# One layer of attention, state model and gated MLP on eight cores: modulation on TensorE, and the state model ahead of attention

**Profiler page.** The page is one execution under the profiler, slowest core; times in us unless marked ns, Lnnn a source line. Parts: engine busy times, 40 slices in busy tenths (PEclk is TensorE's granted clock), DMA queues, the critical chain, the costliest instruction groups (busy, mean ns, idle before and its releaser), DMA issues.

```text
span 488.0 us, 6754 instructions; the slowest of 8 cores (480.8 to 488.0 us)
## 1 busy us (share of the span) xinstructions
PE 384.2 (79%) x2449; PEld 263.6 (54%) x2449; DVE 328.1 (67%) x678; ACT 151.2 (31%) x342; POOL 263.8 (54%) x347
## 2 busy tenths in 40 slices
PE   1479288799969994099988405877989999999996
PEld 0135187688848662076577304862536766666731
DVE  6687599998989899964875999998233223322221
ACT  2564234340023400023467202631211243333320
POOL 0299799999989999989989993010100000000000
PEclk9869779788868886578899855998899999999999
DMA  8999396099990578045702001678999999999200
GB/s 219 299 338 327 67 281 242 9 309 320 291 257 32 173 261 256 0 147 167 246 3 49 8 0 28 134 206 242 304 332 342 342 340 343 330 316 336 101 0 21
DMA packets 22226, 97.85 MB, mean 201 GB/s; under 512 B 3600, under 2 KB 8560, under 8 KB 12082
## 3 DMA queue, kind: packets, MB, share of 16 engines
q1 hardware_dynamic: 21250, 95.73, 62.5%
q10 hardware_dynamic: 944, 1.70, 0.9%
HBM read 95.09 MB, written 2.33 MB: 200 GB/s over the span
## 4 chain that ended last, share of the span: by engine, by line
PE 41%; DVE 11%; DMA 3%; issue 2%; SPq 1%; ACT 0%; DVEq 0%
PE ps L1587 26%; DVE W L1475 4%; PE ps L1944 4%; PE ps L1927 2%; DMA kf_scratch<-Kf 2%; PE ps L1799 2%; PE ps L1755 2%; PE ps L1744 2%; DVE W L1091 1%; DVE tmpB L1091 1%; PE ps L1862 1%; DVE tmpA L1091 1%; DVE smx L1380 1%; PE ps L1872 1%; PE ps L1818 1%
## 5 line engine op out<-in xcount | busy, mean ns | idle before, releaser
L1587 PE MATMUL ps<-ring,h2T 128*67 128x256 f32 x352 | 79.5, 379 | 0.0
L1099 DVE SCALAR_TENSOR_TENSOR cv<-ps,VEC,cv 128x64 f32<-128x64 f32 x88 | 23.0, 282 | 59.9 <-ACT cv L1064 58.3
L1587 PEld LDWEIGHTS ps<-ring,h2T 128*67 128x67 f32 x352 | 47.3, 139 | 23.8
L1196 DVE SCALAR_TENSOR_TENSOR ring<-ring,c_row 128x1024 f32<-128x1024 f32 x32 | 42.6, 1348 | 2.2 <-DMA ring<-in_panels 1.6
L1587 PE MATMUL ps<-ring,hoT 128*66 128x256 f32 (+1 forms) x160 | 41.1, 426 | 0.0
L1587 PE MATMUL ps<-ring,cs 128*2 128x256 f32 x80 | 23.6, 466 | 21.2 <-DMA ring<-in_panels 21.2
L659 POOL TENSOR_TENSOR E<-E,zp 128x256 f32<-128x256 f32 (+5 forms) x56 | 36.7, 656 | 4.4
L1799 PE MATMUL ps<-CP,SBD 128*10 128x128 f32 x256 | 11.6, 331 | 30.5 <-DVE SBD L1091 26.0
L659 POOL TENSOR_TENSOR pt<-E,zp 128x256 f32<-128x256 f32 (+5 forms) x56 | 34.0, 606 | 0.0
L1587 PEld LDWEIGHTS ps<-ring,hoT 128*66 128x66 f32 x160 | 25.6, 161 | 14.3 <-issue 0.9
L786 POOL TENSOR_TENSOR gdiag<-ident,modb 128x1024 f32<-128x1024 f32 x2 | 3.8, 1904 | 47.9 <-PE ps L1872 24.1
(11 more groups left out here) (282 smaller groups left out, 972.2 us busy)
## 6 DMA issues: line engine op xcount, KB each, us to landing
ring<-in_panels SPq DMA_DIRECT2D x79, 1024.0 KB, 14.3
xall<-in_x SPq DMA_DIRECT2D x1, 2048.0 KB, 15.1
TTm<-kf_scratch SPq DMA_DIRECT2D x32, 64.0 KB, 2.7
u_scratch<-ust ACTq DMA_DIRECT2D x6, 256.0 KB, 9.9
ring<-in_panels SPq DMA_DIRECT2D x2, 768.0 KB, 11.9
ustage<-u_scratch SPq DMA_DIRECT2D x8, 192.0 KB, 3.8
ring<-in_panels SPq DMA_DIRECT2D x2, 576.0 KB, 8.8
xall<-in_ctx SPq DMA_DIRECT2D x1, 1024.0 KB, 19.7
```

Source lines behind the costliest of these rows:

```text
L1099: return V_.scalar_tensor_tensor(out=o_, in0=x_, scalar=s, in1=y_, op0=op0, op1=op1)
L1196: ins = V_.scalar_tensor_tensor(out=w[:, i, :] if last else vjunk[:, :], in0=w[:, i, :], scalar=1.0, in1=c_[:, :], op0=ALU.mult, op1=ALU.m ...
L1587: ins = pe.matmul(out_, w_, x_, start=(first and i == 0), stop=(last and i == len(wx) - 1))
```

**Timings so far.**

| | us |
|---|---|
| time, median of 3 runs | 487.22 |
| lowest and highest of the runs | 487.02, 493.56 |
| span of the profiled execution, slowest core | 488.0 |
| spans of the eight cores | 480.8 to 488.0 |
| busy: TensorE, DVE, ACT, GpSimd | 384.2, 328.1, 151.2, 263.8 |
| TensorE busy, granted clock in 0 to 350 us | 19.35 to 25 of 25 us in most windows, 1.47 in 275 to 300; clock 0.52 to 1.00 |
| TensorE busy, granted clock in 350 to 475 us | 123.8 of 125, clock 1.00 |
| bytes moved by DMA, mean rate | 97.85 MB, 201 GB/s |

**Computes.**

```python
mod = jax.nn.silu(c) @ p["w_mod"] + p["b_mod"]            # 1024 -> 6144, for the latents
mod_ctx = jax.nn.silu(c_ctx) @ p["w_mod"] + p["b_mod"]    # the same for the context
h  = modulate(rmsnorm(x, norm1_g), sh1, sc1)              # 512 tokens x 1024
hc = modulate(rmsnorm(ctx, norm1_g), csh1, csc1)          # 256 tokens x 1024
cq, ckv, kr, u, gl = split(h @ p["w_in"])                 # 384, 256, 32, 512, 2048 columns
k, v = mla_kv(ckv, kr)                                    # 8 heads, norm and rotary
a_l = latent_attention(q_l, k_l, v_l, k_c, v_c) @ p["w_o_attn"]
xs_f, xs_b = s5_states(u, p, ...)                         # complex diagonal scans, both directions
s_l = ssm_glu(s5_readout(u, xs_f, xs_b, p), p["w_glu"])
x = x + g1 * ((sigmoid(ga) * a_l + sigmoid(gs) * s_l) @ p["w_out"])
x = x + g2 * conv_ffn(modulate(rmsnorm(x, norm2_g), sh2, sc2), p)   # 2816 hidden
```

**Change tried.** All 24 modulation panels are multiplied on TensorE. The condition vectors lie in 32 stationary columns (two of them not zero), and the eight parts of the sum go to four column groups of one PSUM bank, which a second small product adds up. The products over all tokens are plain float32 products without high and low parts. The state model's four blocks come before attention, mixed with the first four gate panels and the query products; DVE makes all BP and CP tables, GpSimd all E tables. All blocks use two long scans. ACT copies the values out, and the norms of the keys are summed in two long reductions. The SBUF layout and the order of the panels are new.

```diff
-STREAM = ["mod1", "mod1", "mod1v", "mod1v", ..., "ckv", "kr", "u"] + ["mod2"] * 2 + ["u"] + ["mod2"] * 9 \
-    + ["cq"] * 2 + ["ukv"] + ["uq"] * 2 + ["gate"] * 3 + ["mod2", "gate"] * 3 + ["gate", "mod2", "gate", "mod2"] \
+STREAM = ["ckv", "kr"] + ["mod1"] * N_MOD1 + ["u"] * 2 + ["mod1"] * (N_MOD - N_MOD1) + ["cq"] * 2 + ["gate"] * 2 + ["uq"] * 2 \
+    + ["gate"] * 2 + ["ukv"] + ["gate"] * 4 + ["wo"] * 2 + ["glu"] * 4 + ["wout"] * 4 + ["up"] * KF + ["down"] * (KF // 2)
...
 # TensorE
-            def mod1_products(p):
...
-                product(bank[6 + p % 2][0:2, 0:256], [(cs[:, k, :], w[:, k, :]) for k in range(KD)]).then_inc(mod1_pe, 1)
+            def mod_products(i):
+                loaded(pe, MODS[i])
+                if i:
+                    pe.wait_ge(mrow_ready, i)
...
+                for k in range(KD):
+                    m = 32 * (k % 4)
+                    ins = pe.matmul(bank[6][m:m + 32, 0:256], csz[:, k, :], w[:, k, :], start=k < 4, stop=k >= 4)
+            def mod_turn(i):
...
+                    ins = pe.matmul(bank[7][:, c0:c0 + 2], mrow[:, i % 2, P * m:P * m + P], rowsel[:, 0:2], start=True, stop=True)
...
-                    ins = product(bank[t][:, 0:KVL + ROPE], three(h_hi[:, k, rows], h_lo[:, k, rows], kv_hi[:, k, :], kv_lo[:, k, :]),
-                                  first=k == 0, last=k == KD - 1)
+                    ins = pe.matmul(bank[t][:, 0:KVL + ROPE], xnT[:, k, P * t:P * t + P], kvw[:, k, :], start=k == 0, stop=k == KD - 1)
...
+            turn_groups(0)
+            kernels(0)
...
+            states(0)
+            gate_product(0)
+            turn_groups(1)
+            kernels(1)
+            gate_product(1)
+            states(1)
+            outputs(0)
+            query_product(0)
+            query_product(1)
...
+            outputs(2)
+            for t in range(8):
+                key_value_tile(t)
+            outputs(3)
+            for t in range(8, UKV_TILES):
+                key_value_tile(t)
+            for p in range(4, 8):
+                gate_product(p)
...
 # DVE
-            for p in range(3):
-                mod_panel("mod1v", p, MOD1V_COLS, (c_row, ctx_row), mod1v_used)
...
+            V_.wait_ge(bb_ready, 2)
+            bp_table(0)
+            bp_table(1)
...
+            bp_table(2)
+            bp_table(3)
+            V_.wait_ge(cst_in, 16)
+            cp_table(0)
+            cp_table(1)
+            cp_table(2)
...
-                    for d in range(2):
-                        for m in range(PB):
-                            w = W[:, r, d, m, :]
-                            ch(V_.tensor_tensor_scan(w, r8[:, ...].to_broadcast([P, NK]), w, 0.0, ALU.mult, ALU.add))
+                    w, decays = (v.rearrange("p d m k -> p (d m k)") for v in (W[:, r], decay[:, :, :, :]))
+                    V_.tensor_tensor_scan(w, decays, w, 0.0, ALU.mult, ALU.add).then_inc(scanned, 1)
...
+                if b == 0:
+                    cp_table(3)
+                if b == 1:
+                    for p in range(2):
+                        V_.wait_ge(uq_sq, p + 1)
...
 # ACT
+            def key_value_tile(t):
...
+                act.activation(V[t // 2][:, ...], wide[:, :, NOPE:], ACT.Identity, scale=rl[:, t // 2:t // 2 + 1]).then_inc(v_copy, 1)
 # GpSimd
-            bp_table(0)
-            pool.wait_ge(kv_done, LAT_TILES)
-            e_table(0)
-            e_table(1)
...
+            for b in range(NB):
+                if b == NB - 1:
+                    pool.wait_ge(kv_done, LAT_TILES)
+                e_table(b)
 # slots of the late panels: what gives each back
+LATE = ((40.25, "u_group", 3 * NB), (48.25, "y_mm", NB), (81.25, "y_evac", NB), (190.25, "y_mm", NB), (198.25, "gelu_done", 3), ...)
+LATE_TURN = [5, 0, 1, 2, 6, 8, 7, 9, 10, 5, 0, 1, 2, 11, 6]
```

More of the change, by code:

```diff
@@ L89, in positions @@
     last, count = {}, {}
-    back = [stage for stage, n in GIVEN_BACK for _ in range(n)]
-    back = [(stage, back[:i].count(stage)) for i, stage in enumerate(back)]
     for n, stage in enumerate(STREAM):
         n_of.setdefault(stage, []).append(n)
[L94 to L107, removed]
+    mods = n_of["mod1"]
+    n_of["mod1"] = [mods[MOD_TURN.index(p)] for p in range(N_MOD)]
+    for n, stage in enumerate(STREAM):
+        if stage in ("ckv", "kr"):
+            s = None
+        elif stage == "u":
+            s = 3 + n_of["u"].index(n)
+        elif n < n_of["u"][0]:
+            s = (n - 2) % RING
+        elif n < N_LATE:
+            s = (n - n_of["u"][1] - 1) % 3
+        elif n < N_UP:
+            s = LATE_TURN[n - N_LATE]
+        else:
+            s = UP_TURN[(n - N_UP) % len(UP_TURN)]
         slot.append(s)
@@ new lines, in build @@
+        hoT_kb = o[0]
+        hoT = small("hoT", [P, KD, ROWS])
+        oT = at("oT", hoT_kb, [P, 4, ROWS])
+        mrow_kb = o[0]
+        mrow = small("mrow", [P, 2, 256])
+        cqs = at("cqs", mrow_kb, [ROWS, QL])
+        yT = at("yT", mrow_kb, [P, NB, ROWS])
+        ring_kb = [16.25 + 8 * i for i in range(RING)] + [kb for kb, _, _ in LATE]
+        ring = [at(f"ring{i}", kb, [P, PW]) for i, kb in enumerate(ring_kb)]
+        kvw = at("kvw", 56.25, [P, KD, KVL + ROPE])
+        x1a = at("x1a", 140.25, [ROWS, D])
@@ new lines, in build @@
+        junk = at("junk", 136.25, [P, D])
+        xon = at("xon", 144.25, [ROWS, D])
+        xall = at("xall", 89.25, [P, NT, D])
+        xnT = at("xnT", 65.25, [P, KD, NTOK])
+        TMP = at("TMP", 163.25, [P, 44, 32])
+        Bld = at("Bld", 159.25, [P, 2, NP, GC])
+        bbt = at("bbt", 161.25, [P, 2, NP, GC])
+        lat_tok = at("lat_tok", 106.25, [P, NT, KVL + ROPE])
+        lat_junk = at("lat_junk", 206.75, [P, KVL])
+        ckv = at("ckv", 182.25, [P, 2, NTOK])
+        ust = [at(f"ust{i}", 188.25 + 2 * i, [P, SSM]) for i in range(3)]
@@ L396, in build @@
+        sl = [at(f"sl{i}", 157.25 + 0.25 * i, [P, OWN]) for i in range(2)]
+        junk2 = at("junk2", 157.75, [ROWS, 256])
+        actT = at("actT", 113.25, [P, KF, OWN])
         ps = ctx.enter_context(nc.psum_tensor("ps", [P, 8, 512], F32))
@@ L519, in load, with load_stage @@
                 sp.dma_start(ring[SLOT[n]][:, 0:w], a["panels"][n][:, 0:w]).then_inc(raw_in[SLOT[n]], 16)
+            def load_stage(stage, first, end):
+                for p in range(first, end):
+                    load(N_OF[stage][p])
             sp.dma_start(VEC[:, :], a["vectors"]).then_inc(vec_in, 16)
-            sp.dma_start(c_row[:, :], a["c"].rearrange("(o n) -> o n", o=1).to_broadcast([P, D])).then_inc(c_in, 16)
-            load(0)
             sp.dma_start(xall[:, CT_N:, :], a["x"].rearrange("(t p) n -> p t n", p=P)).then_inc(x_in, 16)
@@ L550, in _ @@
-            for b in range(NB):
+            sp.dma_start(x1a[:, :], a["x_own"]).then_inc(own_in, 16)
+            load(MODS[0])
+            load(MODS[1])
+            n = N_OF["ckv"][0]
+            sp.dma_start(kvw[:, :, 0:KVL], a["panels"][n].rearrange("p (k n) -> p k n", k=KD)).then_inc(kv_in, 16)
+            n = N_OF["kr"][0]
+            sp.dma_start(kvw[:, :, KVL:], a["panels"][n][:, 0:KD * ROPE].rearrange("p (k n) -> p k n", k=KD)).then_inc(kv_in, 16)
+            sp.dma_start(Bld[:, :, :, :], a["b"]).then_inc(b_in, 16)
@@ L566, in _ @@
-            for n in range(N_LATE + 5, len(STREAM)):
+                                 kf_dram[b].rearrange("(g c) m -> c g m", c=GC)[:, :, GC * j:GC * j + P]).then_inc(tt_in[b % 2], 16)
+            for i in range(3):
+                sp.wait_ge(u_out[i], 16 * (NT // 3))
+            chunk_tokens(0)
+            chunk_tokens(1)
+            load_stage("gate", 1, 2)
+            load_stage("uq", 0, 1)
+            chunk_tokens(2)
+            kernel_table(0)
+            chunk_tokens(3)
+            load_stage("uq", 1, 2)
@@ new lines, in _ @@
+            kernel_table(1)
+            load_stage("gate", 2, 4)
+            kernel_table(2)
+            load_stage("ukv", 0, 1)
+            load_stage("gate", 4, 6)
+            kernel_table(3)
+            load_stage("gate", 6, 8)
+            for n in range(N_OF["wo"][0], N_UP):
+                load(n)
+                if n == N_OF["wo"][1]:
+                    sp.wait_ge(q_T, 2)
+                    sp.dma_start(x1[:, :], a["x_own"]).then_inc(x1_in, 16)
+            for n in range(N_UP, len(STREAM)):
@@ new lines, in turned_bp @@
+            def turned_bp(b):
+                for q in range(4 * b, 4 * b + 4):
+                    act.wait_ge(bp_T, q + 1)
+                    act.activation(Win_[b][:, q // 2 % 2, q % 2].rearrange("p m n -> p (m n)"), bank[4 + q % 2][:, :], ACT.Copy).then_inc(win_ready, 1)
+            i = N_MOD1
+            for t in range(NT):
+                for k in MOD_AFTER[t]:
+                    if k == KD - 1:
+                        u_rows(t)
+                    mod_row(i)
+                    i += 1
+                if k < KD - 1:
+                    u_rows(t)
+                if t == 0:
+                    latent_columns()
```

(185 more changed lines are left out.)

1217 lines of the change are left out of this document (456 added, 761 removed).

**Effect.** Change in run time: -9.2%.

| | before | after |
|---|---|---|
| executions beside each other, same chip, us | 487.02 to 493.56 | 444.99 and 445.17 |
| ratio of time, 95% interval | | 0.908 (0.901 to 0.916) |
| profiled execution: span of its slowest core, us | 488.0 | 443.4 (the execution took 445.17) |
| TensorE busy / idle in the span, us | 384.2 / 103.8 | 387.4 / 56.0 |
| DVE, GpSimd busy, us | 328.1, 263.8 | 247.1, 141.1 |

Executions in which some cores ran under a lower granted clock and took some per cent longer, three of the new kernel, are left out of the ratios, and a kernel that had no other is judged by its undisturbed cores, those with a mean granted clock above 0.94.

A forecast was written before the change was run, and what follows sets the result against it. The prediction took the start of the glu products as what counts: 315 us against 347.3, after the blocks, gates, attention and output rows. Adding the unchanged 140.7 us of TensorE work gave 456 us, range 437 to 478.

The forecast's parts named there:

- The rest from glu on stays at 140.7 us: From the first glu product to the end: TensorE at full clock, 140.7 us, untouched by the change.
- Modulation: 42.6 us off DVE: Modulation panels: 42.6 us leave DVE; TensorE in four column groups takes 1.3 us a panel, 31 us for 24.
- Plain products cost about as much as three split ones: Front: splits and their waits go, TensorE time stays about equal; u products end near 147 us instead of 131.
- The tables on DVE, 84 us, partly hidden: Seven coefficient tables added on DVE, 84 us, from about 75 to 160, partly hidden under the u products.
- Sixteen short scans become two long ones: First block of the state model: sixteen short scans of 20.1 us become two long ones of 3.4.
- the small key-norm operations: Key norms on DVE: 1.37 us each while GpSimd was busy; after the move GpSimd should be done by then.
- Four blocks at about 13 us each: State model to glu: blocks end at 242 us, gates 272, attention 33, output and gate rows 10; glu at 315.
- The way to a slower kernel: Rival in the blocks: 25 us each, tables 20 us later, glu near 362, about 503 us; slower given 0.05.

**Why the kernel got 9% faster, and where the prediction was right or wrong.**

**The main cause.** Before the change TensorE stood still for 104 of 488 us. Its longest waits behind the front were for two serial stretches of DVE: the norms of the keys ahead of attention (between 175 and 200 us it was idle 11.2 of 25 us), and the recurrence of the state model behind it (23.5 of 25 us between 275 and 300). Both were long because GpSimd made tables at the same time, and DVE's small operations on SBUF then went at GpSimd's pace. DVE's 42.6 us of modulation products added to it in two ways: a part of them lay on the path, and they slowed GpSimd's tables down, so that one of these tables came to stand beside the key norms. The change lifts all of this: it puts the modulation on TensorE, moves the recurrence and the key norms to times at which GpSimd's tables are done, and gives the recurrence long scans, which lose less beside a busy GpSimd.

In the old kernel, with the order of the work left alone, leaving out five of GpSimd's late tables gave 461.9 us (ratio 0.948), cutting most of the second modulation's reading gave 462.4 us (0.949), and both together 447.3 us (0.910). The change has 0.908. The 5% for the late tables lies for the most part in one place: the recurrence of the first block, from its first product to its last small operation, took 34.8 us beside GpSimd's table operations and 11.6 us without them; its sixteen scans alone took 20.1 and 4.1. With the modulation cut, DVE began on the keys 2.9 us earlier, but needed 15.8 instead of 27.3 us for their norms and scaling, as a GpSimd table that had stood beside them was now done before. So at the key norms most of that saving is GpSimd's conflict with DVE again. In the other direction, 76 added GpSimd multiplies in the new kernel made its undisturbed cores (mean granted clock above 0.94) about 30 us slower (medians 467.8 and 438.2 us), and the four blocks took DVE 96.5 us instead of 61.4.

The Trainium skill, "SBUF — State Buffer", section "SBUF: two separate sides", says that DVE and GpSimd share a pair of SBUF ports as an exclusive lock, held for a whole instruction, and that a DVE operation with two SBUF inputs needs it against a GpSimd operation that reads SBUF. The traces agree: with GpSimd busy, DVE's 64x80 operations on two SBUF tiles went from 237 to 860 ns and its scans came one to a GpSimd operation (sixteen of each in 20.1 us, 1.26 us apart), while the operation with one input in PSUM stayed at 950 ns.

**The rest from glu on stays at 140.7 us, so the start of the glu products is what counts.** Right: 141.0 us, and the start moved from 347.3 to 302.4.

**Modulation: 42.6 us off DVE, and column groups on TensorE at 1.3 us a panel.** Right in kind, and too low in size once all of it is counted: the products in column groups took 27.4 us for 24 panels, 1.14 each, but the small product that adds the groups up took 12.6 us more, 40.0 instead of the 31 that were forecast. The DVE side was 14.7 us larger than 42.6, as the three earliest panels were left out of it. And the 42.6 us mattered less by their own length than by what they did to GpSimd, which the prediction does not say. The Trainium skill, "TensorEngine Tiling (Array Packing)", section "When to Use Tiling", names a stationary operand of 32 columns as the case for fourfold column tiling. The trace agrees roughly: at granted clock 1.00 a panel with two columns took 3.5 us (three in 10.5) and one in column groups 1.07, a factor of 3.3; the mean of 4.7 us holds two earlier panels of 6.5 us, one of them at clock 0.55.

**Plain products cost about as much as three split ones, and the front gets no shorter.** Right for the time, and in part luck for the cost. Put alone into the old kernel, plain products gave a ratio of 0.998 (0.994 to 1.001). At granted clock 1.00 a plain product took 0.83 us and three split ones 0.68; they came out about even, 0.83 and 0.78, only because the slowest core of the old kernel had a clock of 0.81 there. The u products of the new kernel ended at 149.1 us where 147 was said, and the first states began at 170.4 where 170 was said.

**The tables on DVE, 84 us, partly hidden.** They took 70.8 us and were wholly hidden: they ended at 141.9 us, and TensorE was at its u products up to 149.1.

**Sixteen short scans become two long ones, 20.1 to 3.4 us.** The number came true, but the account of it is half right. The saving was put down to the form of the scans alone. The same sixteen short scans took 4.1 us in the old kernel once GpSimd was quiet, so beside a quiet GpSimd the long form is worth 0.7 us. Beside a busy GpSimd it is worth much: two long scans took 4.9 us in the new kernel with GpSimd kept busy. Either step alone takes away some 15 to 16 of the 16.7 us, the second adds little, and the change does both. The operations around the scans gained 7.2 us more from the quiet, which the long form cannot give. The prediction saw GpSimd's weight on the small key-norm operations (1.37 us each, 0.21 in the new kernel) and did not apply it to the recurrence. Neither the new order with short scans nor the old order with long ones was run.

**Four blocks at about 13 us each, done by 242 us; gates to 272; attention 33; 10 more: glu at 315.** Each stage was forecast somewhat too long, and this makes up the 12.6 us by which glu began earlier than said. The last block's recurrence ended at 235.5 us instead of 242 (6.5 us), the gates behind it took 1.4 us less beyond that and ended at 264.1, key transposes and attention took 29.4 us instead of 33 (3.6), and the rows up to glu 8.9 instead of 10 (1.1). The sum was thus 456 against 445.2 measured, inside the range of 437 to 478.

**The way to a slower kernel: 25 us a block, with TensorE, ACT and DVE handing the blocks to each other.** It did not happen. From block to block the recurrences ended 21.1, 17.4 and 12.0 us apart, the first two with the last table or the query norms between them. The hand-over was no load on TensorE's side: with 12.8 us of gate products cut out between the blocks, the undisturbed cores had a median of 439.5 us against 438.2, and the four blocks took 62.7 us against 61.5. The chain there is DVE's, and those gates ride along for nothing.

**What stays open.** The worth of the new order by itself was not measured apart from the burdens: the old order reached the same time only with work left out, and the new kernel reaches it with all of the work done. Nor was the long form of the scans tried alone in the old kernel; by the figures above it might have brought up to 15 us of the 26 that quiet brought (an estimate from 20.1 and 4.9 us). How much the new kernel gains from no longer making the splits, over 21 us on DVE, is open too.

**What to carry to other kernels.**

When a row of small vector operations takes many times as long as the same shapes elsewhere in the trace, look at what GpSimd does at that moment, and compare the pace of the two, before changing the form of the operations. Move GpSimd's bulk work to where DVE is idle, reads PSUM or is off the path, and leave it quiet in serial DVE stretches for which TensorE waits. The conflict works both ways: work that leaves DVE also lets GpSimd's work end sooner. To tell two burdens on a path apart, cut each alone and then both, and read in each trace what else moved: here 5.2% and 5.1% gave 9.0% together and looked nearly independent, yet the trace of the modulation cut shows the same conflict at work in its largest piece.

**What the runs showed of the hardware.**

- Sixteen scans of 128x96 took 20.11 us beside GpSimd operations of some 1.2 us, and 4.10 us beside a quiet GpSimd; operations on 128x48 tiles took 1.37 and 0.21 us. For such small operations the price is up to one GpSimd operation each, whatever their own length; some slipped through at 0.19 us. A long scan (128x768) lost much less in proportion, 1.79 to 2.40 us.
- GpSimd lost as well: most of its operations on 128x8 tiles took 1.07 to 1.2 us beside DVE's modulation products of 1.2 us, and 0.2 us once these products were cut.
- The granted clock in the u products differed between the cores of one execution, with the same instructions. These are windows of the kernel before, first its core 6 and then its core 0:

```profile
100.00:125.00 25.00, 25.00 (x96) 20.77 (x96) 22.79 (x41) 4.89 (x8) 23.67 (x27) 0.81 0.98 305
```

```profile
100.00:125.00 25.00, 23.64 (x105) 19.25 (x103) 21.91 (x39) 3.00 (x5) 23.59 (x28) 1.00 0.99 313
```

  In this window of 25 us core 0, at 1.00, ran 105 matmuls where core 6 at 0.81 ran 96. Its span was 7.2 us shorter (480.8 against 488.0); that the clock made this difference was not tested.
- A plain float32 product of 128x512 took two instructions with a mean of 604 ns in the new kernel's listing, but twelve of them passed in 5.15 us of the chain, 0.43 us an instruction: the mean duration of one overlaps with its neighbour and must not be multiplied by the count.
